# First adaLN product as row pairs in four column groups, full first-layer tiles on VectorE, S5 powers by doubling

**Profiler page.** One profiled execution on the slowest core, in us unless ns is written; L12 is line 12 of the kernel. 1 busy time (PEld: TensorE's weight loads), 2 busy tenths in 40 slices (PEclk: granted clock), 3 DMA queues, 4 the chain that ended last, 5 costly groups with the idle time before them and its releaser, 6 DMA issues.

```text
span 912.3 us, 17309 instructions; the slowest of 8 cores (904.0 to 912.3 us)
## 1 busy us (share of the span) xinstructions
PE 863.6 (95%) x7168; PEld 716.5 (79%) x7168; DVE 572.8 (63%) x1028; ACT 332.3 (36%) x556; POOL 207.7 (23%) x365
## 2 busy tenths in 40 slices
PE   4899999978899998999999999999999999899998
PEld 3468777755687777788888888888888899889998
DVE  1879789889535795777777755777773213344420
ACT  4346434466754424544442113444442210131000
POOL 2840058888620122111110000111112220000000
PEclk9999999999998997999999999999999999999999
DMA  8833313346425554455565653555552764989950
GB/s 275 295 117 115 116 48 116 78 136 163 89 93 151 170 187 162 138 208 208 208 224 188 233 207 108 204 183 189 185 169 81 239 201 168 304 295 324 327 167 22
DMA packets 44670, 161.76 MB, mean 177 GB/s; under 512 B 6160, under 2 KB 10672, under 8 KB 38192
## 3 DMA queue, kind: packets, MB, share of 16 engines
q1 hardware_dynamic: 44400, 160.05, 53.0%
q10 hardware_dynamic: 192, 0.61, 0.3%
HBM read 158.11 MB, written 0.43 MB: 174 GB/s over the span
## 4 chain that ended last, share of the span: by engine, by line
PE 66%; DVE 4%; DMA 2%; issue 1%; ACT 1%; SPq 0%; ACTq 0%; DVEq 0%
PE pj L1421 40%; PE pj L1408 8%; PE pb L1408 4%; PE pa L1408 4%; PE pj L1725 2%; DMA ada_w<-in_ada_w 2%; PE pj L1439 1%; PE pj L1814 1%; PE pb L1446 1%; DVE ada_acc L993 1%; DVE w_lo L982 1%; PE pn L1822 1%; PE pj L1729 1%; PE pj L1822 1%; PE pj L1650 0%
## 5 line engine op out<-in xcount | busy, mean ns | idle before, releaser
L677 ACT ACTIVATE w_hi<-w_raw 128x1024 fp32r<-128x1024 f32 (+2 forms) x88 | 96.7, 1101 | 263.2 <-PE pj L1421 250.8
L1421 PE MATMUL pj<-h_hi,w_hi 128*128 128x512 f32 x448 | 179.3, 400 | 2.1 <-ACT gpad L919 1.2
L1421 PE MATMUL pj<-h_hi,w_lo 128*128 128x512 f32 x448 | 174.8, 390 | 0.0
L1421 PE MATMUL pj<-h_lo,w_hi 128*128 128x512 f32 x448 | 174.4, 389 | 0.0
L982 DVE TENSOR_TENSOR w_lo<-w_raw,w_hi 128x1024 fp32r<-128x1024 f32 (+2 forms) x88 | 112.6, 1280 | 77.7 <-ACT w_hi L677 77.3
L993 DVE SCALAR_TENSOR_TENSOR ada_acc<-ada_w,cond,ada_acc 128x256 f32<-128x256 f32 x216 | 111.2, 580 | 0.0
L1421 PEld LDWEIGHTS pj<-h_hi,w_hi 128*128 128x128 f32 x448 | 84.2, 188 | 22.1 <-issue 4.0
L1421 PEld LDWEIGHTS pj<-h_hi,w_lo 128*128 128x128 f32 x448 | 84.1, 188 | 18.3
L1421 PEld LDWEIGHTS pj<-h_lo,w_hi 128*128 128x128 f32 x448 | 84.2, 188 | 17.9 <-issue 1.2
L651 POOL TENSOR_TENSOR hid_lo<-hidf,hid_hi 128x512 fp32r<-128x512 f32 x22 | 29.0, 1320 | 284.4 <-ACT hid_hi L924 284.4
L1421 PE MATMUL pj<-hid_hi,w_hi 128*128 128x512 f32 x176 | 70.2, 399 | 0.0
(11 more groups left out here) (322 smaller groups left out, 1538.6 us busy)
## 6 DMA issues: line engine op xcount, KB each, us to landing
ada_w<-in_ada_w SPq DMA_DIRECT2D x40, 1024.0 KB, 6.3
w_raw<-in_ffn_w_gate SPq DMA_DIRECT2D x24, 512.0 KB, 3.9
w_raw<-in_ffn_w_up SPq DMA_DIRECT2D x24, 512.0 KB, 4.2
w_raw<-in_ffn_w_down SPq DMA_DIRECT2D x16, 704.0 KB, 4.2
ring<-in_ffn_w_gate SPq DMA_DIRECT2D x17, 512.0 KB, 7.4
ring<-in_ffn_w_up SPq DMA_DIRECT2D x17, 512.0 KB, 7.6
ada<-in_ada_w SPq DMA_DIRECT2D x8, 1024.0 KB, 24.3
w_raw<-in_ab_w_in SPq DMA_DIRECT2D x16, 512.0 KB, 4.6
```

The lines of the kernel that those rows point to most:

```text
L677: nc.scalar.activation(w_hi[u][:, 0:k, :], w_raw[u][:, 0:k, :], ACT.Copy).then_inc(w_hi_ready, 1)
L1421: ins = mm(acc[u], w[u][:, j, :], x(j), start=(i == 0 and p == 0), stop=(i == k - 1 and p == 2))
```

**Starting point.**

| what | value |
| --- | --- |
| time, two runs | 913.39 and 933.9 us (median 923.65) |
| the profiled execution's own time | 914.19 us |
| span of the profiled execution, slowest core | 912.3 us (cores 904.0 to 912.3) |
| PE busy | 863.6 us (95%) |
| DVE busy | 572.8 us (63%) |
| ACT busy | 332.3 us (36%) |
| POOL busy | 207.7 us (23%) |
| mean DMA rate | 177 GB/s |

**Computes.**

```python
cond = silu(c)
mod = cond @ ada_w[layer] + ada_b[layer]              # 1024 -> 6144
sh_m, sc_m, g_m, sh_f, sc_f, g_f = split(mod, 6)
h = rms_norm(x, norm_mix_g[layer]) * (1 + sc_m) + sh_m
z = h @ ab_w_in                                       # u, q, k, v; u goes to the S5 scan
a = exp(lam_re * dt) * (cos(lam_im * dt) + i sin(lam_im * dt))
s_t = a * s_(t-1) + bb @ u_t                          # S5, in chunks of 8 steps: powers a^0 .. a^8
```

**Patch.** All eight blocks of the first product are computed on TensorE, in pairs (shift block i, scale block 4 + i), each pair in one PSUM bank. The eight row tiles of `cond` are broadcast to 32 columns and go in turn to four groups of 32 output partitions, two accumulated in each; ScalarE copies the 128x512 result, and four matmuls with a column of quarters sum the groups and turn the rows into columns. VectorE's three sums of the start are gone. VectorE makes the full value of `h` (`hf0`, scale and shift in one instruction) where ScalarE did, scales up to four tiles before the modulation is known, and its buffers are four instead of two. ScalarE takes the two sines ahead of the norm's square root. GpSimd forms the S5 powers in three rounds (1, 2 and 4 powers at once). The waits of SyncE before the fourth weight load are gone, and jobs 0 and 1 take the tiles in another interleaving. Counts of semaphores elsewhere are renumbered (`HALF0` for `ADA_START`). The order of the eight block loads is unchanged.

```diff
 VB = QG + 2
 HALF0 = ADA0 // 2
 
-ROW_BLOCKS = (0, 1, 2, 6, 3)
-START_BLOCKS = (4, 5, 7)
-ROWS_OF = (1, 2, 4, 5)
-STARTS_OF = (1, 2, 2, 3)
-ADA_START = len(START_BLOCKS)
 ADA_IN = 4
...
-        nt0 = [at(f"nt0{i}", 125 + 2 * i, [P, TOK]) for i in range(2)]
-        hf0 = [at(f"hf0{i}", 129 + 2 * i, [P, TOK]) for i in range(2)]
+        nt0 = [at(f"nt0{i}", 125 + 2 * i, [P, TOK]) for i in range(4)]
+        hf0 = [at(f"hf0{i}", 133 + 2 * i, [P, TOK]) for i in range(2)]
         ada_rows = [at(f"ada_rows{i}", 92 + i, [P, ADA]) for i in range(2)]
         drow = at("drow", 105.25, [2 * CH, PAIRS, CH])
-        mod_row = [at(f"mod_row{i}", 107 + i, [1, ADA]) for i in range(2)]
-        ada_acc0 = [[at(f"ada_acc0{i}{r}", (137.5, 103)[i] + r, [P, ADA]) for r in range(2)] for i in range(2)]
+        ada_pair = [at(f"ada_pair{i}", kb, [P, 2 * ADA]) for i, kb in enumerate((103, 137.5))]
 
...
-                wait_pos(sp_e, ada_row_mm, e - 1)
+                sp_e.wait_ge(ada_row_mm, HALF0 + max(e - 1, 0))
...
-            sp_e.wait_ge(ada0_done, ADA0 - ADA_START)
-            sp_e.wait_ge(ada_v, PRODUCTS * ADA_START)
             for n in range(3, J_GLU + 2):
...
             ar, ai = (x.rearrange("p (d k) -> p d k", d=2) for x in (AR, AI))
-            t1, t2 = (x.rearrange("p (d k) -> p d k", d=2) for x in (T1, T2))
             link(nc.gpsimd.memset(powr[0][:, :, :, 0], 1.0))
             link(nc.gpsimd.memset(powr[1][:, :, :, 0], 0.0))
-            for e in range(1, STEPS + 1):
-                pr, pi = powr[0][:, :, :, e - 1], powr[1][:, :, :, e - 1]
-                tt(t1, pr, ar, ALU.mult)
-                tt(t2, pi, ai, ALU.mult)
-                tt(powr[0][:, :, :, e], t1, t2, ALU.subtract)
-                tt(t1, pr, ai, ALU.mult)
-                tt(t2, pi, ar, ALU.mult)
-                tt(powr[1][:, :, :, e], t1, t2, ALU.add)
+            link(nc.gpsimd.tensor_copy(powr[0][:, :, :, 1], ar))
+            link(nc.gpsimd.tensor_copy(powr[1][:, :, :, 1], ai))
+            for e in (1, 2, 4):
+                (pr, pi), (qr, qi) = ((x[:, :, :, 1:1 + e] for x in powr), (x[:, :, :, e:e + 1].broadcast_to([P, 2, PAIRS, e]) for x in powr))
+                t1, t2 = (x[:, :, 0:2 * e].rearrange("p k (d e) -> p d k e", d=2) for x in s5t)
+                tt(t1, pr, qr, ALU.mult)
+                tt(t2, pi, qi, ALU.mult)
+                tt(powr[0][:, :, :, 1 + e:1 + 2 * e], t1, t2, ALU.subtract)
+                tt(t1, pr, qi, ALU.mult)
+                tt(t2, pi, qr, ALU.mult)
+                tt(powr[1][:, :, :, 1 + e:1 + 2 * e], t1, t2, ALU.add)
             for ri in range(2):
                 link(nc.gpsimd.tensor_copy(stepA[:, ri, :, :], powr[0][:, :, :, STEPS]))
...
             a.wait_ge(fill, 2)
+            a.wait_ge(s5d, 2)
+            nc.scalar.activation(s5v[:, 9, :], s5v[:, 8, :], ACT.Sin).then_inc(s5a, 1)
+            nc.scalar.activation(s5v[:, 10, :], s5v[:, 8, :], ACT.Sin, scale=0.5).then_inc(s5a, 1)
             preload(ACT.Sqrt)
             a.wait_ge(n_mm, 1)
             nc.scalar.activation(rms[:, :], pn[:, 0:TT], ACT.Sqrt, bias=eps[:, 0:1], scale=1.0 / D).then_inc(n_sd, 1)
-            a.wait_ge(s5d, 2)
-            nc.scalar.activation(s5v[:, 9, :], s5v[:, 8, :], ACT.Sin).then_inc(s5a, 1)
-            nc.scalar.activation(s5v[:, 10, :], s5v[:, 8, :], ACT.Sin, scale=0.5).then_inc(s5a, 1)
-
-            def row(r):
-
-                a.wait_ge(ada0_done, r + 1)
-                wait_pos(a, row_sp, r - 1)
-                nc.scalar.activation(mod_row[r % 2][:, :], bank[1 + 2 * (r % 2)][0:1, 0:ADA], ACT.Copy).then_inc(row_ev, 1)
+
+            def pair_row(i):
+
+                a.wait_ge(ada_row_mm, i + 1)
+                wait_pos(a, ada_red, i - 1)
+                nc.scalar.activation(ada_pair[i % 2][:, :], bank[1 + 2 * (i % 2)], ACT.Copy).then_inc(ada_row_ev, 1)
 
             def first_high(i):
 
                 a.wait_ge(mod_ready, i + 1)
                 for j in range(2 * i, 2 * i + 2):
                     a.wait_ge(n_t, j + 1)
-                    wait_pos(a, h_ready, j - 1)
                     scale, shift = gain[:, 0, 0, j:j + 1], mod[:, 0, j:j + 1]
-                    nc.scalar.activation(h_hi[:, j, :], nt0[j % 2][:, :], ACT.Identity, bias=shift, scale=scale).then_inc(n_hi, 1)
-                    nc.scalar.activation(hf0[j % 2][:, :], nt0[j % 2][:, :], ACT.Identity, bias=shift, scale=scale).then_inc(n_hf, 1)
+                    nc.scalar.activation(h_hi[:, j, :], nt0[j % 4][:, :], ACT.Identity, bias=shift, scale=scale).then_inc(n_hi, 1)
+            pair_row(0)
             split(0)
-            row(0)
             first_high(0)
-            row(1)
+            pair_row(1)
             split(1)
             first_high(1)
-            row(2)
-            row(3)
-            row(4)
+            pair_row(2)
             first_high(2)
+            pair_row(3)
             first_high(3)
 
...
                 nc.vector.tensor_tensor(sq_first[j][:, :], sq_first[j][:, :], sq_first[j + 1][:, :], ALU.add).then_inc(sq_add, 1)
-            v.wait_ge(n_sd, 1)
-            nc.vector.reciprocal(rms[:, :], rms[:, :]).then_inc(n_rs, 1)
             v.wait_ge(s5g, 1)
             nc.vector.reciprocal(s5v[:, 13, :], s5v[:, 13, :]).then_inc(s5r, 1)
             v.wait_ge(vec_in, 16)
-            v.wait_ge(cond_ready, 1)
-            link(nc.vector.tensor_reduce(quarter[:, :], ident[:, ::32], mybir.AxisListType.X, ALU.add))
-            start_step(0)
-
+            nc.vector.tensor_reduce(quarter[:, :], ident[:, ::32], mybir.AxisListType.X, ALU.add).then_inc(quarter_ready, 1)
             link(nc.vector.tensor_scalar(vecB[:, QG:QG + 1], vecB[:, QG:QG + 1], -1.0 / math.sqrt(HD), None, ALU.mult))
             v.wait_ge(d_in, 16)
             tt(ddiag[:, :, :], drow[:, :, :], eye2.unsqueeze(1).broadcast_to([2 * CH, PAIRS, CH]), ALU.mult)
 
-            def first_low(i):
-
-                for j in range(2 * i, 2 * i + 2):
-                    v.wait_ge(n_hf, j + 1)
-                    nc.vector.tensor_tensor(h_lo[:, j, :], hf0[j % 2][:, :], h_hi[:, j, :].bitcast(F32), ALU.subtract).then_inc(h_ready, 1)
+            v.wait_ge(n_sd, 1)
+            nc.vector.reciprocal(rms[:, :], rms[:, :]).then_inc(n_rs, 1)
+
+            def scaled_first(j):
+                wait_pos(v, n_hf, j - 3)
+                wait_pos(v, n_hi, j - 3)
+                nc.vector.tensor_tensor(nt0[j % 4][:, :], xT[:, j, :], pn[:, wide], ALU.mult).then_inc(n_t, 1)
+
+            def full_first(j):
+                v.wait_ge(n_t, j + 1)
+                wait_pos(v, h_ready, j - 1)
+                nc.vector.tensor_scalar(hf0[j % 2][:, :], nt0[j % 4][:, :], gain[:, 0, 0, j:j + 1], mod[:, 0, j:j + 1],
+                                        ALU.mult, ALU.add).then_inc(n_hf, 1)
+
+            def low_first(j):
+                v.wait_ge(n_hf, j + 1)
+                v.wait_ge(n_hi, j + 1)
+                nc.vector.tensor_tensor(h_lo[:, j, :], hf0[j % 2][:, :], h_hi[:, j, :].bitcast(F32), ALU.subtract).then_inc(h_ready, 1)
+            v.wait_ge(n_bc, 1)
+            for j in range(4):
+                scaled_first(j)
             for i in range(HALF0):
 
-                v.wait_ge(row_sp, ROWS_OF[i])
-                v.wait_ge(ada_red, STARTS_OF[i])
-                first_modulation(i)
-                if i == 0:
-                    v.wait_ge(n_bc, 1)
-                for j in range(2 * i, 2 * i + 2):
-                    wait_pos(v, n_hf, j - 1)
-                    nc.vector.tensor_tensor(nt0[j % 2][:, :], xT[:, j, :], pn[:, wide], ALU.mult).then_inc(n_t, 1)
-                if i == 0:
-                    start_step(1)
                 if i < 2:
                     low(i)
-                first_low(i)
-                if i == 1:
-                    start_step(2)
+                v.wait_ge(ada_red, i + 1)
+                first_modulation(i)
+                full_first(2 * i)
+                full_first(2 * i + 1)
+                low_first(2 * i)
+                low_first(2 * i + 1)
+                if i < 2:
+                    scaled_first(2 * i + 4)
+                    scaled_first(2 * i + 5)
             v.wait_ge(h_ready, KD)
 
...
-            def mod_row_of(r, parts=(0, 1)):
-
-                e = ROW_BLOCKS[r]
-                pe.wait_ge(ada0_in[e], 16)
-                wait_pos(pe, row_ev, r - 1)
-                for part in parts:
-                    for k in range(part * KD // 2, (part + 1) * KD // 2):
-                        ins = mm(bank[1 + 2 * (r % 2)][0:1, 0:ADA], cond[:, k:k + 1], ada0[e][:, k, :], start=(k == 0), stop=(k == KD - 1))
-                    if part == 1:
-                        ins.then_inc(ada0_done, 1)
-
-            def row_columns(r):
-
-                pe.wait_ge(row_ev, r + 1)
-                for b in range(ADA // P):
-                    c = ADA // P * ROW_BLOCKS[r] + b
-                    ins = mm(pb[:, c:c + 1], mod_row[r % 2][0:1, P * b:P * b + P], ident[0:1, 0:1], start=True, stop=True)
```

(93 more changed lines are left out.)

**Estimate beforehand.** The prediction took the front to be bound by compute order: job 2 starts 10 us earlier and the rest moves with it, less one to two microseconds for a lower clock, so 914 us becomes 905, between 898 and 912.

**Outcome.** Run time went down by 0.79%.

| | before | after |
| --- | --- | --- |
| median of all executions | 931.59 us (10) | 928.16 us (11) |
| lowest | 911.79 us | 906.22 us |
| ratio after/before | | 0.9921, 95% interval 0.9891 to 0.9952 |
| profiled execution: its time, the span of its slowest core | 914.19, 912.3 us | 906.23, 904.4 us |
| jobs 0 and 1 end, mean of 8 cores (range) | 60.8 us (59.3 to 62.8) | 52.3 us (50.0 to 54.6) |

The change is faster by 0.8%, about 7 us. The medians are those of all executions, and in most executions of either kernel some cores show a lower granted clock and take longer; the ratio and the profiled executions are free of that, the medians are not.

What follows compares the result with a forecast made beforehand.

Steps and rivals of the forecast that it cites:

- bound by the order of compute: First 63 us: compute order sets the front; transfers are nearly idle from 42 us, job 2 starts at 62.96.
- the last block's landing: Front, transfers: last adaLN block lands near 41.5 us, order unchanged; the remaining work of jobs 0 and 1 follows it.
- that sum: From the landing: products, column sums, modulation, tiles, last matmuls (2 to 3 us); jobs 0 and 1 end near 50 us.
- The column sums: Behind the last block's landing: the copy and the column sums take 0.6 us each.
- the products: TensorE, directly behind the last block's landing: its products take 1.1 us.
- two full and two low tiles: After the modulation (0.4 us): these tiles at 0.6 to 0.7 us each, 2.7 us in all.
- the eight blocks: First product on TensorE: all eight adaLN blocks need about 8 us or less instead of 20.
- the split and the low part of its weights: Between jobs 0 and 1 and job 2: job 2 waits for both, 1.1 + 1.2 us.
- The lower clock: TensorE, less busy up to 50 us, may be granted 1.2 GHz for longer; costs one to two microseconds.
- The forecast start of 52.5 us: Job 2 starts near 52.5 us instead of 62.96, 10 us earlier.
- the powers would be done near 43 us: GpSimd: 48 small power operations become 18, begun 4 us sooner, end near 43 us and hold nothing back.
- from 914 us: Base of the whole time: 914 us before the change, leaving 905 us after it.

**Why the prediction came near on the gain and missed the measured time.**

The main cause, stated outright: matrix job 2, the first behind the two that take the tiles of `h` as they arrive, starts at 54.7 us instead of 62.4 (mean of the eight cores), 7.7 us earlier, and what lies behind it moves with it. It took two releases at once. TensorE's products of the modulation blocks fell from 20.1 us for five blocks, with three more on VectorE, to 11.1 us for all eight (slowest core of each kernel), so that jobs 0 and 1 end 8.5 us earlier; and GpSimd's last copy of an S5 power, which begins at 43.9 us instead of 58.4, no longer holds VectorE, which must make the low part of job 2's weights behind its first S5 table. With the powers, the sines and ScalarE's full tiles as they were, and the rest of the change in, job 2 started at 60.4 us; with the new powers and sines alone at 61.3; with everything but the full tiles on VectorE at 55.8; with all at 54.7. The single gains of 2.0 and 1.1 us don't add up to the 6.6 of both. Even the 2.0 came by way of the powers: job 2 started 3.9 us after the last copy began, in that run on all cores and before the change on seven of eight, and the copy began 1.9 us earlier. How much of the 8.5 us at the end of jobs 0 and 1 is due to the column groups, and how much to the new order of these jobs and to VectorE's shorter list, no run separates.

- That the front was bound by the order of compute and not by transfers was right: job 2 starts 7.7 us earlier with the order of the loads unchanged. The Trainium skill, in "TensorE: Matmul & The Clock Gate", "Part 3: Packing small matmuls — row/col tiling", says that small matmuls placed at different tile positions run concurrently in the array. By that rule, the trace agrees: 251 ns an instruction for the one-row products before, 66 ns in four column groups (2.1 us for 32), a factor of 3.8.
- That the last block's landing, at about 41.5 us, would set the end of jobs 0 and 1 was wrong, if by little. It landed at 41.8 to 43.7 us. On the slowest core, where it landed at 42.9, TensorE had no pause from 34.93 to 53.78 us, and the last pair's products ran from 44.95 without a wait for a transfer. The tail was TensorE's own queue: five groups of six matmuls with two pairs of blocks and two sets of column sums between them, and the last twelve. On the three cores without the half clock in that stretch TensorE came to the last pair at 41.2 to 41.7 us, just before the landing, and had no wait, as the pair's other block came first; there the two chains were nearly even, and jobs 0 and 1 ended at 50.0 to 50.6 us, as the forecast of 50 had it.
- Single terms of that sum were off. The column sums were put at 0.6 us, the time for one block, and a pair's take 0.95; the products were put at 1.1 us, and a pair in full takes 1.93, of which the last block's half is 1.07; two full and two low tiles were put at 2.7 us and ran from 50.01 to 52.22, 2.2 us. That the sum still met 50 us on three cores is in part luck, as it followed a chain on which TensorE did not wait.
- That the eight blocks would take TensorE about 8 us or less was too low. With the clock at 1.00 throughout (the run with extra matmuls) they took 9.7 us on average, as a block that comes alone takes 1.07 where a pair takes 1.93; on the slowest core of the changed kernel, where one pair at the half clock took 3.35, they took 11.1.
- That job 2 would follow jobs 0 and 1 after the split and the low part of its weights, 1.1 and 1.2 us, was right: it starts 2.4 us behind them on every core.
- The lower clock was foreseen, at one to two microseconds. On five of the eight cores the half clock lasted past 38 us, into the stretch in which TensorE has no pause, and there job 2 started at 55.9 us on average; on the other three it came earlier, with pauses still to hide it, and job 2 started at 52.7. That is 3.2 us where it hits, the slowest core among them, and 2.0 on the mean of all eight. With five extra matmuls in the pauses the clock stayed at 1.00 on all cores and job 2 started at 53.5, on those five cores 2.2 us earlier and on the other three 0.4 later. The forecast start of 52.5 us is met only by those three cores. Its 10 us, less one to two for the clock, left a gain of 9 on the time; 7.7 came at job 2.
- That the powers would be done near 43 us and not hold anything back was right (43.9), though they began 2.8 us sooner on average and not 4. What was not seen is how much hung on it: with the old powers and sines put back, the full tiles being on ScalarE in both runs, job 2 starts 4.6 us later. The way from there to the scan is 1.2 to 2.5 us longer than 64.0 on the four cores that can be compared, where TensorE pauses 4.1 to 7.1 us before job 2 and goes on at the half clock.
- That what follows moves with job 2 was right: 64.0 us to the first scan step on every core of both kernels, and the mean core span of the two profiled executions fell from 908.2 to 900.7 us, 7.5 us for 7.7.
- The time itself, 905 us with a range of 898 to 912, missed: the median is 928.16 us. The step that failed is the base of the sum, "from 914 us". It took the profiled execution's 914 us, beside the lower (913.39) of two times that lay 20 us apart, as the level, and left the other, 933.9, out of range and forecast. The runs showed that this level is the exception: of the eleven executions of the changed kernel two took 906.2 us, 1.2 above the forecast, and in the other nine, which took 921.8 to 976.9 us, at least two cores had a mean granted clock of 0.956 or less. Against that base the forecast was a factor of 905/914 = 0.990; measured is 0.9921 (0.9891 to 0.9952), so the gain was right within the interval, and the change stayed within 2%, to which the prediction gave 0.89. From 923.65, the median that was on the table, the same factor gives 914, and from 933.9 it gives 925, so that even a range over both times would have ended below the 928.16. The kernel before, too, took over 925 us in six of its ten executions (median 931.59). Why cores of one execution have the lower clock and those of another have not is open.

**What to carry to other kernels.**

When a stage opens with several engines, each with its own chain to the same start, list for each chain when it would be done if the others were free, and shorten them down to the same time: here the edits to either chain alone gave 1.1 and 2.0 us and both together 6.6. Give the engine that has waits a look at its clock as well: here the half clock that came after pauses of about 2 us cost 3.2 us on the cores where it fell into the full stretch. And where two times of a kernel lie 2% apart, forecast the ratio, and let the range of the time contain both levels.

**What the runs showed of the hardware.**

- After a pause of 6.8 us TensorE came back at half clock, and matmuls of 128x512 were 0.43 us apart instead of 0.23. "TensorE: Matmul & The Clock Gate" in the Trainium skill, section "HAM oscillation — how this bites in real kernels", tells of waits for transfers of about 3 to 5 us between short bursts, after which each burst starts throttled. By that rule, the trace agrees for this longer pause.
- In the changed kernel shorter pauses came before the half clock as well: none of those between 20 and 36 us was over 2.2 us, and all eight cores fell to it, at different moments, which spread the start of job 2 over 4.6 us.
- Five matmuls whose result is not used, put into these pauses, kept the granted clock at 1.00 on all cores from 20 to 50 us, made the start of job 2 1.2 us earlier on average, and brought it within 1.8 us over the cores.
- GpSimd's elementwise operations grow much less than their size here: mostly 0.26 us for 128x32 and 0.41 to 0.47 us for 128x128. In the two kernels without VectorE's block sums 18 operations on up to four powers took 9.5 us and 48 on one power took 18.4; in the two with these sums they took 11.1 and 21.3. That the same operations take longer there is measured; why is not shown.
